# Attention stage: SyncE's orders for the fold of the cross-attention weights stand one pair's step ahead

## The chip, the cores and the metric

The kernel runs on all 8 cores of one Trainium2 chip. Each core computes one of the eight batch rows from start to end, and no core waits for another. The metric is the device time of the slowest core in microseconds (us).

## What is computed

A trunk of two layers over 2048 positions of width 1024. Layer 0 mixes a gated delta rule with multi-head latent attention (4 heads, 128-query blocks, a block-causal mask); layer 1 is a gated linear recurrence. After each mixer stand a cross-attention of 4 heads into 256 memory tokens and a dense feed-forward network. The change touches the sweep of layer 0's latent attention, and beside it the preparation of the cross-attention weights:

```python
# latent attention, for each block of 128 queries
s = (q_nope @ k_nope.T + q_pe @ k_pe.T) * MLA_SCALE
p = softmax(where(key_chunk <= q_chunk, s, -inf))
out_b = p @ v
# cross-attention of both layers
q = h @ wq;  k, v = split(mem_n @ wkv, 2)
o = softmax(q @ k.T * XA_HD**-0.5) @ v
return o @ wo
```

The memory tokens do not depend on `h`. So the kernel folds the weights once: A = wq times k transposed (the scores are then `h @ A`), and VW = v times wo. This fold is called the preparation here.

## The kernel before

**The sweep.** It has 64 units, one for each head and query block. They are taken in pairs: a pair's step `s` (from -1 to 33) handles one large and one small block of one head. In step `s` TensorE (PE) computes the scores of units 2s+2 and 2s+3 and multiplies the probabilities of units 2s-2 and 2s-1 with the values. VectorE (DVE) takes the maxima of units 2s+2 and 2s+3, ScalarE (ACT) their exponentials (tile `P`). SyncE (SP) orders a DMA that transposes `P` into `PT`. The `PT` ordered in step `s` is read by PE in step `s+2`. A buffer of `P` and one of `PT` are used again two steps later.

**The preparation.** It runs four times, p = 0 to 3, once for each half of each layer's cross-attention weights, inside the sweep. Its 80 pieces of PE work are given out by the table `PREP_AT`: with K0 and K1 in step 8p+1, V0 and V1 in 8p+2, nothing in 8p+3, A0 to A2 in 8p+4, A3 to A5 in 8p+5, A6, A7 and W0 in 8p+6, W1 to W3 in 8p+7, W4 to W7 in 8p+8. Each piece waits until ACT or DVE has copied the piece ahead of it out of its PSUM bank. The pieces share SBUF buffers, which gives this order of transfers:

1. GpSimd (POOL) loads the key half of `xa_wkv` into `W1`, once the last fold stored from `W1` (`fast`) has landed. K0 waits for it.
2. POOL loads the value half into `W2`, once PE is through with W7 of the last preparation. V0 waits for it.
3. POOL loads `xa_wq` into `W1`, once PE is through with K1, and `xa_wo` into `W2`, once PE is through with V1.
4. SP orders the turn: one DMA that transposes `W1` into `WT`. It waits for `xa_wq` and for the store of the last `WT` (`fvst`). A0 waits for the turn.
5. The folded A pieces go to `W1`, and SP orders their store to `fold_a` in HBM. The folded W pieces go to `WT`, and SP orders their store to `fold_v`.

In every row of a trace below, `W` is `W1` or `W2`.

**SP's order.** SP takes its list one by one and waits where an order isn't yet allowed. `at_sp` writes it: in each step first the two transposes `PT<-P` (each waits for its exponentials), then in every fourth step two transposes `mixT<-ob`, then the preparation's orders of that step. The lines in the trace are those of helpers: L169 is a transposing DMA and L172 a plain DMA of SP, L164 a DMA that POOL orders, L100 every matmul, L116 an ACT activation, L119 a copy by ACT, L141 a copy by DVE, and L92 a wait.

Of the kernel before, what the change touches and what calls it, by code (L numbers as in the profile page):

```python
# [599 lines left out]
PREP_STEP = {n: s for s, ns in PREP_AT.items() for n in ns}  # L600
PREP_LAST = {(s[0], s[1]): n for n, s in enumerate(PREP)}
# [20 lines left out]
def prep_sp_mem(k, f):  # L622
    sp = k.sp
    sp.dma(f["mgain"], k.dram["mem_norm"].partition_broadcast(128)).then_inc(k.landed("mgain"), 16)
    for t in range(2):
        sp.dma(f["memt"][t], k.dram["mem"][t * 128:(t + 1) * 128, :]).then_inc(k.landed("memt%d" % t), 16)
    for t in range(2):
        sp.wait_ge("mh", t)
        sp.dma_t(f["memT"][:, :, t * 128:(t + 1) * 128], f["mh"][t]).then_inc(k.landed("memT", t), 16)


def prep_sp_turn(k, f, p):
    sp = k.sp
    sp.wait_ge("ldq", p)
    if p:
        sp.wait_ge("fvst", p - 1)
    sp.dma_t(f["WTq"], f["W1"][:, :, :].rearrange("p a b -> p (a b)")).then_inc(k.landed("wqT", p), 16)
# [7 lines left out]
def prep_sp_store(k, f, p, which):  # L645
    sp = k.sp
    l, hf = p // 2, p % 2
    prep_done(sp, PREP_LAST[(p, which)])
    if which == "A":
        sp.dma(k.fa[l].rearrange("p (c n) -> p c n", n=D)[:, :, hf * 512:(hf + 1) * 512], f["W1"][:, :, :]).then_inc(  # L650
            k.landed("fast", p), 16)
    else:
        sp.dma(k.fv[l][:, hf * 4 * D:(hf + 1) * 4 * D], f["WT"][:, :, :].rearrange("p c n -> p (c n)")).then_inc(
            k.landed("fvst", p), 16)
# [1114 lines left out]
def halves(i):  # L1769

    nk = (i + 1) * 128
    return [(0, nk)] if nk <= 1024 else [(0, 1024), (1024, nk)]
# [9 lines left out]
def at_sp(k, f):  # L1782
    sp = k.sp
    sp.wait_ge("krd", 3)
    sp.dma(f["kr"][64:128, :], f["kr"][0:64, :]).then_inc(k.landed("krc"), 16)
    sp.wait_ge("qrd", 3)
    sp.wait_ge("pj", 23)
    for h in range(4):
        for i in range(2):
            p0 = 64 * (h % 2) + 32 * i  # L1790
            sp.dma(f["qr"][h // 2][p0:p0 + 32, :], f["qo"][i][32 * h:32 * h + 32, :]).then_inc(k.landed("qrc", h, i), 16)
    prep_sp_mem(k, f["prep"])
    sp.wait_ge("qrc", 3, 1)
    for s in range(-1, 34):
        for n in (2 * s + 2, 2 * s + 3):
            if n < 64:
                h, i, r = UNITS[n]
                b = n // 2 % 2
                sp.wait_ge("aP", n, len(halves(i)) - 1)
                if n >= 4:  # L1800
                    sp.wait_ge("apv", n - 4)
                sp.dma_t(f["PT"][r][b][:, 0:i + 1, :], f["P"][r][b][:, 0:(i + 1) * 128]).then_inc(
                    k.landed("aPT%d%d" % (r, b), n), 16)
        for n in (2 * s - 2, 2 * s - 1):
            at_sp_out(k, f, n)
        for p in range(4):
            if s == 8 * p + 3:
                prep_sp_turn(k, f["prep"], p)
            if s == PREP_STEP[PREP_LAST[(p, "A")]] + 1:
                prep_sp_store(k, f["prep"], p, "A")  # L1810
            if s == PREP_STEP[PREP_LAST[(p, "W")]] + 1:
                prep_sp_store(k, f["prep"], p, "W")


def at_sp_out(k, f, n):

    if n < 0 or n >= 64 or UNITS[n][0] != 3:
        return
    h, i, r = UNITS[n]
    j = n // 8 % 2  # L1820
    k.sp.wait_ge("aoc", n)
    k.sp.dma_t(f["mixT"][:, 4:8, i * 128:(i + 1) * 128], f["obs"][r][j][:, :, :].rearrange("p h d -> p (h d)")).then_inc(
        k.landed("amx%d%d" % (r, j), n), 16)
# [932 lines left out]
def mixer0(k):  # L2756
    f = l0_map(k)
    g = gd_map(k, f)
    k.ca = ca_map(k, f["mix_top"])
    l0_sp(k, f)  # L2760
    at_sp(k, f)
    gd_sp(k, g)
    l0_pool(k, f)
    at_pool(k, f)
    gd_pool(k, g)
    l0_pe(k, f)
    at_pe(k, f)
    gd_pe(k, g)
    l0_act(k, f)
    at_act(k, f)  # L2770
    gd_act(k, g)
    l0_dve(k, f)
    at_dve(k, f)
    gd_dve(k, g)
    w_o = k.dram["e_w_out"][0].rearrange("(kc kp) n -> kp kc n", kp=128)
    return mix_out_xattn(k, 0, MT, f["mixT"], k.ca, w_o, None,
                         lambda i: [("gmx0", 14), ("gmx1", 15), ("don", 15), ("hSb", 15)])
# [94 lines left out]
```

## Time and profile before

| what | us |
|---|---|
| median of 3 runs (2996.91 to 3011.71) | 3002.18 |
| the profiled execution, its own time | 2996.93 |
| its span on the slowest core | 2995.9 |
| the eight cores' spans | 2971.7 to 2995.9 |
| the sweep with the preparation, from its first transpose to its last fold store | about 388 to 712 of the span |

The profiled execution lies 5.25 us below the median. Its span is the time from the first to the last instruction of the slowest core, and 1.0 us of its own time lies around it. PE is busy in 70% of the span.

### The profile page before, as it was taken

What the parts mean: (1) busy time and instruction counts of PE and PEld (TensorE: products, weight loads), DVE (VectorE), ACT (ScalarE), POOL (GpSimd) and SP (SyncE); (2) the same over time, 40 slices, a digit from 0 to 9 for tenths busy, and PEclk for the clock granted to TensorE, in tenths of its full rate; (3) what the DMA queues carried; (4) which work ended last, traced back from release to release, by engine and by line L of the source; (5) the groups of instructions that cost most, each with busy time, mean ns of one, the idle gap of its engine ahead of it and who ended that gap; (6) DMA issues with size and microseconds to landing.
All of it is one profiled execution on the core that took longest, in us unless ns stands there. A gap on an engine that the chain in (4) does not pass through costs nothing.

```text
span 2995.9 us, 31890 instructions; the slowest of 8 cores (2971.7 to 2995.9 us)
## 1 busy us (share of the span) xinstructions
PE 2093.6 (70%) x10909; PEld 1000.4 (33%) x10909; DVE 1235.4 (41%) x1714; ACT 990.3 (33%) x1940; POOL 483.0 (16%) x334
## 2 busy tenths in 40 slices
PE   1777566663555458855998998765419845997998
PEld 0322233332444333322443443322103312443443
DVE  3666544433444436761231111447726761221211
ACT  1564233432333334431121111556625531121111
POOL 0000000000222213330112103002113330112102
PEclk9998778875667569977999999787659977998999
DMA  8111289874122352257523630301042256624631
GB/s 151 43 45 31 46 142 166 149 144 112 32 49 50 61 191 53 43 88 115 71 43 49 79 43 14 44 7 15 0 109 41 43 98 105 78 39 96 84 43 57
DMA packets 410859, 214.64 MB, mean 72 GB/s; under 512 B 268998, under 2 KB 390024, under 8 KB 409548
## 3 DMA queue, kind: packets, MB, share of 16 engines
q0 software_dynamic: 130976, 90.20, 21.5%
q1 hardware_dynamic: 279724, 122.40, 18.4%
q8 instruction: 90, 1.47, 0.2%
q14 instruction: 69, 0.57, 0.1%
HBM read 219.99 MB, written 16.96 MB: 79 GB/s over the span
## 4 chain that ended last, share of the span: by engine, by line
PE 48%; DVE 17%; DMA 12%; ACT 8%; issue 8%; SPq 6%; POOL 1%; DVEq 0%; ACTq 0%; POOLq 0%
PE ps L100 48%; SPq L169 5%; DVE xc L136 4%; DMA hT<-hb 2%; ACT junk L116 2%; ACT P L116 2%; DVE hb L136 2%; DVE mx L147 1%; DVE tm L136 1%; DVE nb L131 1%; DMA W<-xa_wkv 1%; DMA Td<-Y 1%; DVE A L153 1%; DMA wout<-o_w_out 1%; DMA PT<-P 1%
## 5 line engine op out<-in xcount | busy, mean ns | idle before, releaser
L100 PE MATMUL ps<-hT,wg 128*128 128x512 bf16 x1408 | 339.1, 384 | 122.4 <-DMA hT<-hb 92.3
L127 DVE TENSOR_TENSOR actT<-tmp,ps 128x512 bf16<-128x512 f32 x176 | 121.1, 688 | 558.3 <-PE ps L100 519.6
L100 PE MATMUL ps<-hT,wu 128*128 128x512 bf16 x1408 | 334.1, 380 | 0.0
L100 PE MATMUL ps<-wout,actT 128*128 128x512 bf16 x1408 | 304.5, 379 | 4.0 <-DVE actT L127 4.0
L116 ACT ACTIVATE tmp<-ps 128x512 f32<-128x512 f32 x176 | 105.1, 597 | 487.8 <-PE ps L100 487.7
L100 PEld LDWEIGHTS ps<-hT,wg 128*128 128x128 bf16 x1408 | 138.8, 99 | 293.2 <-issue 130.9
L116 ACT ACTIVATE junk<-ps 128x1024 bf16<-128x1024 f32 x96 | 98.1, 1022 | 339.7 <-PE ps L100 339.7
L100 PEld LDWEIGHTS ps<-wout,actT 128*128 128x128 bf16 x1408 | 137.5, 98 | 171.0 <-issue 5.8
L100 PEld LDWEIGHTS ps<-hT,wu 128*128 128x128 bf16 x1408 | 138.4, 98 | 168.3 <-issue 3.8
L100 PE MATMUL ps<-fVW,PT 128*128 128x512 bf16 x512 | 121.1, 392 | 51.1 <-DMA PT<-P 51.1
L100 PE MATMUL ps<-fA,xhT 128*128 128x512 bf16 x512 | 120.7, 391 | 37.0 <-ACT P L116 33.4
L158 POOL TENSOR_TENSOR x_sb<-x_sb,tmp 128x1024 f32<-128x1024 f32 x32 | 85.5, 2673 | 347.2 <-DVE tmp L136 347.2
L136 DVE SCALAR_TENSOR_TENSOR tmp<-ps,prs,fg 128x1024 f32<-128x1024 f32 x32 | 41.1, 1284 | 243.2 <-ACT prs L116 243.2
L147 DVE TENSOR_REDUCE amx<-ps 128x1 f32<-128x1024 f32 (+7 forms) x96 | 85.5, 910 | 115.1 <-PE ps L100 113.9
L164 POOL DMA_DIRECT2D wg<-ffn_w_in x44 | 38.8, 882 | 537.2 <-PE ps L100 537.2
L116 ACT ACT_TABLE_LOAD x49 | 62.9, 1283 | 179.9 <-PE ps L100 135.2
L136 DVE SCALAR_TENSOR_TENSOR xc<-ps,pcolc,xc 128x509 f32<-128x509 f32 (+1 forms) x180 | 113.2, 643 | 17.0 <-ACT xc L116 3.0
L116 ACT ACTIVATE P<-ps,nb 128x256 bf16<-128x256 f32 x128 | 59.0, 473 | 182.2 <-DVE nb L131 182.2
L100 PE MATMUL ps<-hT,wqkv 128*128 128x512 bf16 (+1 forms) x480 | 94.4, 346 | 29.7 <-DVE xc L136 23.5
L158 POOL TENSOR_TENSOR x_sb<-x_sb,ty 128x1024 f32<-128x1024 f32 x32 | 80.3, 2510 | 194.7 <-DVE ty L136 194.7
L100 PE MATMUL ps<-wout,mT 128*128 128x512 bf16 x256 | 66.0, 417 | 59.9 <-DMA wout<-o_w_out 52.0
L158 POOL TENSOR_TENSOR x_sb<-x_sb,tm 128x1024 f32<-128x1024 f32 x32 | 75.0, 2344 | 180.3 <-DVE tm L136 180.3
(277 smaller groups left out, 3352.2 us busy)
## 6 DMA issues: line engine op xcount, KB each, us to landing
wg<-ffn_w_in POOLq DMA_DIRECT2D x44, 512.0 KB, 6.1
wu<-ffn_w_in POOLq DMA_DIRECT2D x44, 512.0 KB, 7.9
wout<-ffn_w_out POOLq DMA_DIRECT2D x4, 2816.0 KB, 29.3
xs<-x SPq DMA_DIRECT2D x16, 512.0 KB, 4.8
W<-xa_wkv POOLq DMA_DIRECT2D x8, 1024.0 KB, 13.0
x_sb<-x SPq DMA_DIRECT2D x8, 1024.0 KB, 17.3
y<-x_sb SPq DMA_DIRECT2D x4, 2048.0 KB, 8.2
W<-xa_wq POOLq DMA_DIRECT2D x4, 1024.0 KB, 12.0
```

Source lines behind the costliest of these rows:

```text
L100: ins = self.h.matmul(out, a, b, start=(start and i == 0), stop=(stop and i == n - 1))
L116: return self.h.activation(out=out, in_=in_, func=func, **kw)
L127: return self.h.tensor_tensor(out=out, in0=in0, in1=in1, op=op)
L131: return self.h.tensor_scalar(out=out, in0=in0, scalar1=s1, scalar2=None, op0=op0)
L136: return self.h.scalar_tensor_tensor(out=out, in0=in0, scalar=scalar, in1=in1, op0=op0, op1=op1)
L147: return self.h.tensor_reduce(out=out, in_=in_, axis=AX.X, op=op)
L153: return self.h.tensor_tensor_scan(out=out, data0=d0, data1=d1, initial=init, op0=ALU.mult, op1=ALU.add)
L158: return self.h.tensor_tensor(out=out, in0=in0, in1=in1, op=op)
L164: return self.h.dma_start(out=out, in_=in_)
L169: return self.h.dma_start_transpose(out=out, in_=in_)
```

## The change

The three conditions that place the preparation's orders in SP's list each name a step earlier. The turn goes from step 8p+3 to 8p+2, the store of the folded A from 8p+7 to 8p+6, the store of the folded W from 8p+9 to 8p+8. All waits on semaphores stay as they are, and so do the lists of the four other engines.

```diff
         for n in (2 * s - 2, 2 * s - 1):
             at_sp_out(k, f, n)
         for p in range(4):
-            if s == 8 * p + 3:
+            if s == 8 * p + 2:
                 prep_sp_turn(k, f["prep"], p)
-            if s == PREP_STEP[PREP_LAST[(p, "A")]] + 1:
+            if s == PREP_STEP[PREP_LAST[(p, "A")]]:
                 prep_sp_store(k, f["prep"], p, "A")
-            if s == PREP_STEP[PREP_LAST[(p, "W")]] + 1:
+            if s == PREP_STEP[PREP_LAST[(p, "W")]]:
                 prep_sp_store(k, f["prep"], p, "W")
```

This is a piece of the difference in SP's list, in steps 6 to 10, around the two stores of preparation 0 (`fold_a`, `fold_v`). A line with + is its place now, a line with - its place before. `PT_109` and `PT_110` are the two buffers of the large blocks, `PT_113` and `PT_114` those of the small ones.

```order
 L169 DMA_TRANSPOSE PT_114<-P_112 128x7x128
+L172 DMA fold_a<-W_118 1024x1x512
 L169 DMA_TRANSPOSE PT_109<-P_107 128x14x128
 L169 DMA_TRANSPOSE PT_113<-P_111 128x6x128
-L172 DMA fold_a<-W_118 1024x1x512
 L169 DMA_TRANSPOSE PT_110<-P_108 128x14x128
 L169 DMA_TRANSPOSE PT_114<-P_112 128x6x128
 L169 DMA_TRANSPOSE mixT<-ob_121 128x4x128
 L169 DMA_TRANSPOSE mixT<-ob_122 128x4x128
+L172 DMA fold_v<-WT 128x4096
 L169 DMA_TRANSPOSE PT_109<-P_107 128x14x128
 L169 DMA_TRANSPOSE PT_113<-P_111 128x6x128
```

Each store has passed the two transposes of one step. The store of `fold_v` now directly follows the transposes of step 8.

The next piece of SP's list is the turn of preparation 1 (`WT<-W_118`), in steps 9 to 12; the step to which each pair of transposes belongs can be counted from the piece above.

```order
-L172 DMA fold_v<-WT 128x4096
 L169 DMA_TRANSPOSE PT_110<-P_108 128x14x128
 L169 DMA_TRANSPOSE PT_114<-P_112 128x6x128
+L169 DMA_TRANSPOSE WT<-W_118 128x32x128
 L169 DMA_TRANSPOSE PT_109<-P_107 128x13x128
 L169 DMA_TRANSPOSE PT_113<-P_111 128x5x128
-L169 DMA_TRANSPOSE WT<-W_118 128x32x128
```

The turn has passed the two transposes of step 11. The same moves repeat in the other preparations. Of the last one only the turn changes place: behind its last `PT<-P` no transpose is left for the store of `fold_a` to pass, and the last store of `fold_v` stays behind the last `mixT<-ob`.

## Rows read from the trace of the kernel before

**Rows 1.** The page: the span.

```profile
span 2995.9 us, 31890 instructions; the slowest of 8 cores (2971.7 to 2995.9 us)
```

**Rows 2.** Busy time by stretch: engines with counts, PEclk, DMA share, GB/s.

```profile
438.00:475.00 37.00, 32.29 (x224) 16.22 (x224) 21.37 (x40) 23.40 (x50) 0.00 (x0) 0.94 0.62 119
475.00:487.00 12.00, 2.20 (x10) 0.97 (x10) 2.82 (x7) 0.00 (x0) 1.75 (x2) 0.70 1.13 171
487.00:524.00 37.00, 22.43 (x167) 13.77 (x166) 12.44 (x26) 11.59 (x26) 1.63 (x2) 0.78 0.97 185
```

**Rows 3.** What PE waited for, 384 to 730: us, times, longest.

```profile
PE ps L100 <- DMA WT<-W: 48.4, 4, 14.1
PE ps L100 <- DMA W<-xa_wkv: 32.1, 3, 11.3
PE ps L100 <- DMA PT<-P: 11.5, 7, 2.8
```

**Rows 4.** The chain that ended last, preparation 1: start, us, what.

```profile
457.44 0.70 DVE W L141
...
468.70 6.30 DMA fold_a<-W
...
475.52 10.84 DMA W<-xa_wkv
486.37 0.14 issue
486.50 7.30 PE ps L100 x51
...
493.87 5.05 SPq L169
...
501.72 0.53 SPq L172
...
502.41 7.95 SPq L169
...
510.51 2.83 SPq L169
...
513.49 1.48 SPq L169
...
516.90 6.69 DMA WT<-W
```

**Rows 5.** SP's transposes ahead of the first and third A store.

```profile
458.35 3.64 SPq L169 DMA_TRANSPOSE PT<-P  x2
...
621.26 2.90 SPq L169 DMA_TRANSPOSE PT<-P  x2
```

**Rows 6.** The same chain at the third A store, and at turns 0 and 3.

```profile
426.85 1.22 SPq L169
...
432.00 6.72 DMA WT<-W
...
629.38 5.98 DMA fold_a<-W
...
667.55 2.71 SPq L169
...
676.13 6.72 DMA WT<-W
```

**Rows 7.** DVE's last copy of preparation 0 (W7), in order of time.

```profile
474.40 0.69 DVE L141 CAST WT<-ps 128x512 bf16<-128x512 f32 x1 [2.82 <-PE ps L100]
```

**Rows 8.** Landing of the load of `xa_wq` in preparation 1 (ordered 493.6).

```profile
L164 POOL DMA_DIRECT2D W<-xa_wq x1: 873/873/873, 493.6 to 493.6; - x1
...
DMA to landing us min/median/max: 9.9/9.9/9.9
```

**Rows 9.** The loads of `xa_wkv` in preparation 0, their landing; SP beside them.

```profile
L164 POOL DMA_DIRECT2D W<-xa_wkv x2: 893/905/917, 386.8 to 387.8; - x2
...
DMA to landing us min/median/max: 11.4/14.6/17.8
...
388.09 10.22 SPq L169
```

**Rows 10.** PE in order of time: K0, K1, and a product with values.

```profile
486.50 3.57 PE L100 MATMUL ps<-memT,W 128*128 128x256 bf16 x16 [9.80 <-DMA W<-xa_wkv]
...
491.10 1.91 PE L100 MATMUL ps<-memT,W 128*128 128x256 bf16 x16
...
533.05 1.17 PE L100 MATMUL ps<-V,PT 128*128 128x128 bf16 x18
```

## The prediction

> **What bounds the kernel now.** I read the views in this order: the page, the busy time by stretch, PE's waits, the chain that ended last, and then single orders. The kernel's time is the span of one core [rows 1], and the four preparations lie one behind the other in its first quarter. The busy time by stretch shows two kinds of stretch. In 438 to 475 PE works for 32.3 of 37 us and the DMA engines are at 0.62 of their time. In 475 to 487 PE works for 2.2 of 12 us, in 487 to 524 for 22.4 of 37, and the DMA share is 1.13 and 0.97 [rows 2]. So PE and its partners bound the A and W pieces, and transfers bound the K and V pieces and the start of A.
>
> PE's waits name those transfers. It waits three times for the load of `xa_wkv` (32.1 us in all, call it the K wait) and four times for the turn (48.4 us, the A wait) [rows 3]. Together that is 80.5 us, and more than that the change can't take from these two waits.
>
> The chain of preparation 1 shows what each wait hangs on [rows 4]. The folded A pieces are finished at 458.1 (DVE, 457.44 + 0.70). The store `fold_a` is ordered only at 468.70 and takes 6.30 us. The load of `xa_wkv` follows at 475.52 and takes 10.84 us, and K0 starts at 486.50. Then SP is on the chain from 493.87: two transposes, the store `fold_v` at 501.72, two more at 502.41 and 510.51, two more from 513.49, and at 516.90 the turn, 6.69 us. Both times the chain goes through SP's list, and what stands ahead there is a pair of `PT<-P` that PE needs later than it needs the turn.
>
> **The change, part by part.**
>
> *The store of A.* It now follows the transposes of step 8p+6. These end at 458.35 + 3.64 = 461.99 in the first case and at 621.26 + 2.90 = 624.16 in the third [rows 5], against stores at 468.70 [rows 4] and 629.38 [rows 6]. The store is 6.7 us earlier in the first and 5.2 us in the third; I take the mean, 6.0, for the second. Its own condition doesn't hold it, since the last A piece is copied at 458.1. The load of `xa_wkv` waits for nothing but this store. The K waits are on average 32.1 / 3 = 10.7 us, so each is long enough to give all of that back. The sum is 17.9 us. The fourth store has nobody behind it.
>
> *The turn.* It now follows the transposes of step 8p+2. In preparation 0 these end at 426.85 + 1.22 = 428.07 and the turn stood at 432.00: 3.9 us. In preparation 3 they end at 670.26 and the turn stood at 676.13: 5.9 us [rows 6]. In preparation 1 they end at 513.34 and the turn stood at 516.90: 3.6 us [rows 4]. For preparation 2 I take the mean of its neighbours, 4.7. The sum is 18.1 us. The turn also waits for `xa_wq`, which landed at 493.6 + 9.9 = 503.5 [rows 8], 9.8 us ahead of the turn's new place; both move by the same amount with K1. It waits for `fold_v` of the preparation before, which is ordered a step earlier too.
>
> *What now stands behind the turn.* The two transposes of step 8p+3 are ordered about 5 us later, since a turn keeps SP that long (the chain shows the whole 6.7 us to its landing). PE reads them in step 8p+5. In preparation 1 that is at 533.05 [rows 10], 533.05 - 516.90 = 16.2 us behind the order of the turn. Order of the turn, 6.7 us, and two transposes of 1.5 us with some 3 to 4 us to land come to about 13. This is hidden, by 3 us; without that cover it would cost what it lacks.
>
> *The store of W.* It now follows step 8p+8. W7 is copied at 474.40 + 0.69 = 475.1 [rows 7], when SP is still at that step's own transposes, so SP does not stand still for it. The order itself is 0.53 us [rows 4]. Its megabyte leaves the crowded stretch between K1 and the turn and goes to the time of the K wait, ahead of the transposes of step 8p+9. Nothing waits for it but the turn. I cost it at nothing, with two bounds. Below: the transpose right behind the old store took 7.95 us to order and an unhindered one 1.48 [rows 4], so up to 6.5 us in each of three preparations (19.4 us) could come back. Above: the same 6.5 us could be lost at its new place, if the transposes of step 8p+9 stand behind it. I take the middle, since the store only moves from one crowded stretch to another.
>
> *What the earlier load meets.* Before, the load of `xa_wkv` in preparation 1 had only the small `mixT` transposes beside it. Now it has the two `PT<-P` of step 8p+8 too. Preparation 0 shows that case: the first load landed after 11.4 us against 10.84, but the transpose beside it kept SP for 10.22 us [rows 4, 9]. So the load loses 0.6 us, three times: 1.8 us. SP's delay there falls into the K wait, and step 8p+9's transposes only come 7.4 us behind K0 (493.87 - 486.50).
>
> *TensorE's clock.* K0's 16 matmuls took 3.57 us and K1's, alike, 1.91 [rows 10]. The granted clock was 0.70 in 475 to 487 [rows 2], a mixture of the levels 1.2 and 2.4 GHz, and it had fallen while PE stood idle in the K wait. A shorter wait may keep the upper level. That is worth up to 1.7 us in each of seven waits, 12 us. I take nothing for it, as a remaining wait of 4 to 10 us still is a wait.
>
> The sum is 17.9 + 18.1 - 1.8 = 34.2 us. From the profiled execution's own time, 2996.93, that gives 2962.7; the median of the runs lies 5.3 us higher, so I forecast **2968 us**. Everything behind the sweep starts when its last pieces are done, so the gain is carried to the end.
>
> **A second way to the same sum.** In preparation 1 the DMA engines are full from 475 to 524 [rows 2]. That stretch now starts 6.7 us earlier. It loses the two transposes of step 11 and takes in the two of step 8, which cancel. What is left to win is idle time within it: 0.03 of 37 us on the average, but about 3 us around 491 to 494, when the loads had landed and the next was ordered at 493.6; the store of `fold_v` can fill it. This gives 6.7 + 3 = 9.7 us, and the first sum has 6.7 + 3.6 - 0.6 = 9.7 for the same preparation.
>
> The Trainium skill speaks against a full gain here: its page "DMA: Bandwidth & Descriptors", section "Queues, rings and completion order", says that each DMA engine goes round the queues that have work, a packet of each at a time. By that rule the order on SP's list takes no work from the 16 engines, and an order put ahead beside a load only shares them. The trace agrees so far as it shows a transpose that kept SP for 10.22 us beside two loads. The forecast would then be that of the first rival below.
>
> **The rivals.**
>
> *A. The engines are full, and the head start of the K wait is spent before the turn.* The transposes of step 8 and `fold_v` crowd the loads, and the turn comes no earlier than its own two passed transposes make it. For it speaks the share of 1.13 and 0.97, against it the idle 3 us. The gain is the turn's 18.1 us: 2984 us.
>
> *B. Nothing that can be measured.* The turn is held by another condition, for example by `fold_v` that lands late, and the K wait moves into a V wait, because the load of the values depends on W7, which hardly moves. Against it: that load stands right behind the first one and landed ahead of its use. Gain 0 to 15 us: about 2994.
>
> *C. Slower.* The place is SP between the store of A and the turn. A transpose beside a load kept it 10.22 us instead of 1.5 [rows 4, 9], 8.7 more. If both transposes of step 8, both of step 10 and the turn are each stretched so, that is 5 x 8.7 = 43 us in a preparation, less the 10.7 us of the K wait in which SP stands idle anyway: the turn is ordered 32 us later where 10 are won, so 22 us are lost in each of three, and the time is 3063 at the worst. It decides from a stretch of 10 us per preparation on. Against it speaks that the loads end: a preparation has 4 loads of 1 MB as before, and no more transposes than before can stand beside them. The mild case, a third of the 22 us, gives 3002 + 22 = 3024, and that is its time.
>
> *D. More than forecast.* `fold_v` out of the crowded stretch brings its 6.5 us, and the clock stays up after shorter waits. 34 + 10 to 25: 2950.
>
> **How the numbers follow.** Forecast 0.66 (2957 to 2979 on its own), A 0.16, B 0.05, C 0.04, D 0.09. To leave out no more than 2 in 10 the range must take in D and most of A: 2948 to 2987. A change of 0.5%, 15 us, is about what this measurement can tell from none. Faster by more than that: the forecast, D and most of A (2984 is 18 us below), 0.88. Within: B and the rest of A, 0.09. Slower: 0.03.
>
> **What would show it.** In the changed kernel `fold_a` is ordered right behind the transposes of step 8p+6, and PE's wait for `xa_wkv` is 32.1 - 16 = about 16 us over three. The wait for the turn falls from 48.4 to about 30. PE's wait for `PT<-P` stays near 11.5 us. The load of `xa_wkv` takes 11 to 12 us. The stretch from K0 to the landing of the turn, 37.1 us in preparation 1, is 3 to 4 us shorter. The prediction is wrong if the load of `xa_wkv` takes as much longer as it starts earlier, if the turn still waits for something when its place in the list has come, or if PE stands before a `PT` that is now behind the turn.

## The result, and the profile after

The changed kernel is faster: the ratio of its time to that of the kernel before is 0.9924, with a 95% interval of 0.9896 to 0.9953. On 3002 us that is 23 us (14 to 31), where 34 were forecast. The medians are 2984.37 and 3002.18 us over seven runs each; executions in which four or eight cores ran at a clearly lower clock are in these medians and not in the ratio, and for the one profiled execution of that kind below (turn ahead, outputs later) the sweep and the waits are the means of the four other cores. The profiled execution took 2973.16 us.

The page of the changed kernel begins with its span, on core 1:

```profile
span 2972.1 us, 31890 instructions; the slowest of 8 cores (2941.6 to 2972.1 us)
```

Two slowest cores of two executions are a poor pair for a difference of 20 us. So the experiments are also read by the length of the **sweep**: from the order of the first `PT<-P` to the order of the last `fold_v`, on each of the eight cores. Before it took 318.5 to 330.2 us, mean 325.1. After it took 290.8 to 311.8, mean 302.6. The difference, 22.5 us, is most of the gain: the spans of the eight cores are shorter by 26.2 us on the average, and from the last `fold_v` to the end a core takes 2273 us before and 2270 after.

What PE waited for, 384 to 700 us, in total, times and longest, stands against [rows 3]:

```profile
PE ps L100 <- DMA PT<-P: 33.1, 7, 10.7
PE ps L100 <- DMA W<-xa_wkv: 17.1, 5, 7.4
PE ps L100 <- DMA WT<-W: 16.5, 4, 7.2
```

The wait for the turn fell by 31.9 us and that for `xa_wkv` by 15.0. But PE now waits 33.1 us for `PT`, 21.6 more than before. Part of the head start was handed on as a new wait. The five waits for `xa_wkv` are also a sign: three are K0's, and two are V0's for the value half, which never had to wait before.

Preparation 1 shows where it goes. These are SP's orders in order of time; the store of A stands right behind the transposes of step 6:

```profile
455.88 2.23 SPq L169 DMA_TRANSPOSE PT<-P  x1
458.21 0.63 SPq L172 DMA_DIRECT2D fold_a<-W  x1
```

And this is the chain that ended last, over the same stretch as [rows 4]:

```profile
467.57 4.44 SPq L169
...
472.16 2.84 SPq L169
...
475.10 4.54 SPq L169
...
479.74 3.60 SPq L169
...
483.44 0.52 SPq L172
...
484.12 12.82 SPq L169
...
497.09 3.52 SPq L169
...
500.76 10.81 SPq L169
...
511.71 1.20 SPq L169
...
513.06 6.95 DMA WT<-W
```

The chain no longer goes through `fold_a` and the load of `xa_wkv`. From 467.57 to the turn it is SP's list. The two transposes of step 8 take 4.44 and 2.84 us to order, the small `mixT` ones 4.54 and 3.60, where 1.2 is usual. The store of W stands at 483.44. The first transpose of step 9, right behind it, keeps SP for 12.82 us, the first of step 10 for 10.81. The turn comes at 513.06. Before, it came at 516.90, on another core [rows 4].

On this core the loads slowed down as well. These are the value half of `xa_wkv` (ordered 470.6) and `xa_wq` (ordered 482.8), each with its time to landing:

```profile
L164 POOL DMA_DIRECT2D W<-xa_wkv x1: 873/873/873, 470.6 to 470.6; - x1
...
DMA to landing us min/median/max: 18.1/18.1/18.1
```

```profile
L164 POOL DMA_DIRECT2D W<-xa_wq x1: 873/873/873, 482.8 to 482.8; - x1
...
DMA to landing us min/median/max: 18.1/18.1/18.1
```

`xa_wq` took 9.9 us before [rows 8]. As means of the cores it took 10.4, 13.6 and 15.6 us in preparations 1, 2 and 3 before and 17.7, 17.8 and 12.5 after. The value half took 15.0 us before and 15.1 after, over all three.

The busy time by stretch gives the traffic (columns as in [rows 2]; the last two are the DMA share and GB/s). The share adds up the times of the packets, so it passes 1 where packets of one engine overlap. First the changed kernel, core 1:

```profile
484.00:492.00 8.00, 4.92 (x22) 2.81 (x22) 2.81 (x6) 0.15 (x1) 0.00 (x0) 0.70 1.52 87
492.00:500.00 8.00, 8.00 (x56) 4.25 (x53) 3.83 (x8) 4.20 (x9) 0.75 (x1) 0.87 1.16 259
465.00:520.00 55.00, 35.56 (x206) 18.55 (x205) 17.97 (x37) 15.84 (x35) 3.38 (x4) 0.67 1.23 162
```

Then the kernel before, core 3:

```profile
488.00:490.00 2.00, 2.00 (x11) 1.31 (x9) 0.00 (x0) 0.00 (x0) 0.00 (x0) 0.50 1.24 208
512.00:524.00 12.00, 0.27 (x2) 0.24 (x3) 0.00 (x0) 0.00 (x0) 0.00 (x0) 0.50 1.00 190
475.00:524.00 49.00, 24.63 (x175) 14.73 (x175) 15.25 (x33) 11.59 (x26) 3.38 (x4) 0.76 1.01 182
```

From 488 to 490 before, only a load was in flight, at 208 GB/s, and from 512 to 524 almost only transposes, at 190. From 484 to 492 after, loads, the W store and transposes were in flight together and 87 GB/s were moved, but 259 in the 8 us behind it, so a short stretch says little. The last row of each group covers the whole way from the load of the key half to the landing of the turn, and both hold 8.92 MB. Before they took 49 us, after 55. So on these cores the same bytes took longer when they were mixed otherwise.

That isn't so everywhere. This table has the time from the order of the load of the key half to the start of A0, on the eight cores:

| preparation | before us (mean) | after us (mean) | forecast change | measured change |
|---|---|---|---|---|
| 1 | 48.1 to 50.4 (49.3) | 46.3 to 62.8 (53.8) | -3.0 | +4.5 |
| 2 | 48.4 to 50.5 (49.5) | 44.2 to 56.9 (50.2) | -4.1 | +0.7 |
| 3 | 45.7 to 48.1 (47.0) | 38.8 to 44.3 (41.1) | -5.3 | -5.9 |

The forecast column is the prediction's own: the turn's gain less the 0.6 us of the load. Preparations 1 and 2 miss it by 7.5 and 4.8 us, and preparation 3 beats it by 0.6. The sum, 11.7 us, is the difference between 34.2 and 22.5. Over all 24 stretches the engines moved 170 GB/s before and 176 after, at shares of 1.00 and 1.21; single stretches had 160 to 182 before and 144 to 205 after. So mixing did not lower the mean rate. It made packets take longer and the stretches unequal.

A difference between the preparations stands in POOL's orders. The load of the value half waits for W7 and so doesn't move ahead with the load of the key half. Preparation 1, before on core 3 and after on core 1:

```profile
475.52 1.75 POOL L164 DMA_DIRECT2D W<-xa_wkv  x2 [58.90 <-DMA fold_a<-W]
...
465.11 0.89 POOL L164 DMA_DIRECT2D W<-xa_wkv  x1 [50.28 <-DMA fold_a<-W]
470.60 0.87 POOL L164 DMA_DIRECT2D W<-xa_wkv  x1 [4.61 <-PE ps L100]
482.80 0.87 POOL L164 DMA_DIRECT2D W<-xa_wq  x1 [11.33 <-PE ps L100]
```

Before, the second load stood 0.9 us behind the first and landed 2 us ahead of the order of `xa_wq`. After, it stands 6.2, 5.4 and 3.1 us behind in preparations 1, 2 and 3, and lands 4.5 and 3.8 us behind that order in the first two and 0.4 ahead of it in the third, as means. The two preparations that lost time are the two in which these loads came to overlap. No run changes this overlap alone, so it stays a likely part of the cause and isn't shown.

PE's new wait in preparation 1 stands in front of a product with the values, in step 11:

```profile
508.84 1.65 PE L100 MATMUL ps<-V,PT 128*128 128x128 bf16 x14 [8.40 <-DMA PT<-P]
```

### The profile page after: what moved, and what is told of

It is laid out like the page before. It is cut to its first block, busy times and chain, and to the rows that moved or that the text cites. A ratio compares the mean times of both kernels' runs of the same rounds, so it can differ in the third digit from the quotient of the medians.

```text
span 2972.1 us, 31890 instructions; the slowest of 8 cores (2941.6 to 2972.1 us)
## 1 busy us (share of the span) xinstructions
PE 2108.0 (71%) x10909; PEld 1009.2 (34%) x10909; DVE 1236.0 (42%) x1714; ACT 990.7 (33%) x1940; POOL 483.0 (16%) x334
## 4 chain that ended last, share of the span: by engine, by line
PE 48%; DVE 17%; DMA 11%; ACT 9%; issue 8%; SPq 6%; POOL 1%; DVEq 0%; ACTq 0%; POOLq 0%
PE ps L100 48%; SPq L169 6%; DVE xc L136 4%; DMA hT<-hb 3%; ACT junk L116 2%; ACT P L116 2%; DVE hb L136 2%; DVE tm L136 1%; DVE mx L147 1%; DVE nb L131 1%; DVE A L153 1%; DMA WT<-W 1%; DMA Td<-Y 1%; DMA PT<-P 1%; DMA wout<-o_w_out 1%
## 5 line engine op out<-in xcount | busy, mean ns | idle before, releaser
L100 PE MATMUL ps<-fA,xhT 128*128 128x512 bf16 x512 | 122.8, 395 | 37.0 <-ACT P L116 33.1
L136 DVE SCALAR_TENSOR_TENSOR tmp<-ps,prs,fg 128x1024 f32<-128x1024 f32 x32 | 41.1, 1284 | 243.2 <-ACT prs L116 243.2
L164 POOL DMA_DIRECT2D wg<-ffn_w_in x44 | 38.8, 882 | 538.9 <-PE ps L100 538.9
L136 DVE SCALAR_TENSOR_TENSOR hb<-x_sb,rsp,g 128x1024 bf16<-128x1024 f32 x32 | 90.9, 2842 | 28.4 <-ACT rsp L116 28.4
## 6 DMA issues: line engine op xcount, KB each, us to landing
x_sb<-x SPq DMA_DIRECT2D x8, 1024.0 KB, 14.9
```

Source lines behind the costliest of these rows:

```text
L100: ins = self.h.matmul(out, a, b, start=(start and i == 0), stop=(stop and i == n - 1))
L136: return self.h.scalar_tensor_tensor(out=out, in0=in0, scalar=scalar, in1=in1, op0=op0, op1=op1)
L164: return self.h.dma_start(out=out, in_=in_)
```

## The experiments

Every sweep below is the mean over eight cores in one profiled execution; the ratio is that to the kernel before on the same chip, with its 95% interval. The last three columns are PE's waits within the sweep, mean over the cores.

| kernel | sweep us | ratio | xa_wkv | turn | PT |
|---|---|---|---|---|---|
| before | 325.1 | 1 | 28.9 | 52.3 | 9.8 |
| the change | 302.6 | 0.9924 (0.9896 to 0.9953) | 13.5 | 20.3 | 29.5 |
| the change, again | 302.0 | 0.9936 (0.9895 to 0.9977) | 14.7 | 21.7 | 26.9 |
| turn only | 314.0 | 0.9951 (0.9932 to 0.9970) | 29.4 | 36.4 | 12.2 |
| A store only | 320.8 | 0.9956 (0.9932 to 0.9979) | 15.0 | 49.4 | 19.0 |
| W store only | 318.7 | 0.9999 (0.9980 to 1.0019) | 29.5 | 41.5 | 10.9 |
| turn and A store | 301.2 | 0.9954 (0.9928 to 0.9981) | 14.9 | 38.2 | 8.8 |
| the change, W store ordered by ACT | 309.7 | 0.9930 (0.9893 to 0.9968) | 30.9 | 28.6 | 12.4 |
| the change, short V load | 284.3 | 0.9847 (0.9773 to 0.9921) | 9.8 | 27.3 | 12.3 |
| before, short V load | 326.1 | 0.9990 (0.9965 to 1.0015) | 28.6 | 51.7 | 11.0 |
| the change, turn ahead of its step | 289.3 | 0.9853 (0.9800 to 0.9907) | 12.8 | 9.2 | 29.5 |
| before, turn ahead of its step | 309.7 | 0.9908 (0.9873 to 0.9943) | 30.1 | 26.4 | 16.4 |
| turn ahead, outputs later | 292.9 | 0.9868 (0.9841 to 0.9895) | 17.5 | 20.7 | 11.1 |

**The turn alone.** Of the change's three edits only this one:

```diff
-            if s == 8 * p + 3:
+            if s == 8 * p + 2:
                 prep_sp_turn(k, f["prep"], p)
```

> Only the turn stands a step ahead; both stores stay in their old places. The sweep (first PT transpose to last fold_v store, mean over the eight cores) took 325.1 us before and 302.6 after. Theory F says that the 12 us missing from the forecast 34 are lost because the store of W now stands in SP's list ahead of the transposes of step 8p+9. Theory L says that they are lost because the loads, which start earlier, now run beside the transposes of steps 8 to 10 and hold them. Here neither acts, so both expect the turn's own 16 to 18 us: sweep 307 to 309, ratio about 0.994, PE's wait for the turn down from about 52 us to about 35, its wait for xa_wkv unchanged near 29.

The wait for the turn fell by 15.9 us as expected, that for `PT` rose by 2.4, and the sweep is 11.1 us shorter, where 16 to 18 were expected. The ratio agrees with the expectation within its interval. The turn's order is worth most of its price, not all.

**The A store alone.**

```diff
-            if s == PREP_STEP[PREP_LAST[(p, "A")]] + 1:
+            if s == PREP_STEP[PREP_LAST[(p, "A")]]:
                 prep_sp_store(k, f["prep"], p, "A")
```

> Only the store of A stands a step ahead. PE's wait for xa_wkv should fall from about 29 us to about 12 under both theories. Theory F expects that the 16 to 18 us reach the end of the sweep: 307 to 309 us, ratio about 0.994. Theory L expects that the transposes of steps 8 to 10 are now held by the loads and PE's wait for PT or for the turn grows by half of it or more: sweep 316 to 320, ratio about 0.997.

The wait for `xa_wkv` fell by 13.9 us, as both theories had it. Of that, 9.2 us came back as a wait for `PT`, and the sweep is only 4.3 us shorter. The order of the store works, and much of what it wins is lost behind it, without the W store's having moved. That speaks for L by the sweep. The cores differ widely here, 305 to 343 us, so 4.3 is a rough figure; the ratio has a gain of 13 us, with 6 to 20 in its interval, which holds both theories' numbers.

**The W store alone.** The third edit by itself:

```diff
-            if s == PREP_STEP[PREP_LAST[(p, "W")]] + 1:
+            if s == PREP_STEP[PREP_LAST[(p, "W")]]:
                 prep_sp_store(k, f["prep"], p, "W")
```

> Only the store of W stands a step ahead. The wait for xa_wkv stays, so SP stands idle for some 15 us after it has ordered this store, and the store can drain there. Theory F then expects no loss from it here, since the transposes of step 8p+9 come later than the store's landing: sweep 320 to 327, the best case from taking the store out of the stretch between K1 and the turn. A loss here of over 3 us would say that the store slows the load itself. Theory L expects 325, no change. Ratio 0.998 to 1.001.

The wait for the turn fell by 10.8 us and the sweep by 6.4: taken out of the crowded stretch between K1 and the turn, the store frees it. PE's wait for `xa_wkv` didn't grow (29.5 against 28.9), though the value half, which PE needs later, took 18.3 us to land where it was 15.0. The ratio shows no gain; 6.4 us of 3000 is just outside its interval, 0.9980 to 1.0019. The sweep of 318.7 lies 1.3 us below theory F's range and 6 below theory L's 325.

**Turn and A store, W store in its old place.**

> The turn and the store of A stand a step ahead; the store of W stays in its old place behind the transposes of step 8p+9. This is the change without the edit that theory F blames. Theory F expects the forecast's full gain of about 34 us: sweep 288 to 294, ratio about 0.988, PE's wait for PT back near 10 us from about 30. Theory L expects about what the whole change gave: sweep 300 to 305, ratio about 0.992, PE's wait for PT 25 to 35.

The wait for `PT` is back at 8.8 us as theory F said, and the sweep is 301.2, as theory L said. The 18 us went to the wait for the turn instead (38.2 against 20.3). So F names the place of the new wait rightly and not its cause. By the sweep, the sum is the same wherever the W store stands. By the ratio the gain here is 14 us (6 to 22); the interval holds neither L's 24 us nor F's 36 and lies nearer to L's.

**The W store ordered by ScalarE,** out of SP's queue. The helper waits for the last two W copies and orders the store with `act.dma`:

```diff
+        for p in range(4):
+            if s == PREP_STEP[PREP_LAST[(p, "W")]]:
+                prep_act_store(k, f["prep"], p)
```

> The whole change, but the store of W is ordered by ScalarE at the end of its step 8p+8, so it is out of SP's list and queue. So far: sweep 325.1 us before, 302.6 with the change, 301.2 with the turn and the A store alone. Theory O (order) says that the missing gain is lost because transposes stand behind something in SP's own queue: then PE's wait for PT falls to about 10 us without the turn's wait growing, sweep about 290, ratio 0.988. Theory M (mixing) says that loads and transposes beside each other make the DMA engines slower in all, whoever orders them: then the sweep stays at 299 to 306 and the wait only changes its name, ratio about 0.993.

The sweep is longer than both expected, 309.7 us; the ratio, 0.9930, is that of the whole change. ScalarE orders the store earlier than SP did (in preparation 1 some 7 us behind the load of the key half, SP 17 us behind it), and it runs beside both halves of `xa_wkv`. The value half took 16.8 to 26.1 us to land in preparation 1, 21.1 as a mean, where it was 15.6 with the store in SP's list. The longest is on core 6:

```profile
L164 POOL DMA_DIRECT2D W<-xa_wkv x1: 873/873/873, 475.3 to 475.3; - x1
...
DMA to landing us min/median/max: 26.1/26.1/26.1
```

The wait for `xa_wkv`, K0's and V0's together, rose from 13.5 to 30.9 us. Theory O's 290 us and 0.988 are not met: taking the store out of SP's queue doesn't bring the missing gain back. As the store also comes 10 us earlier, counted from that load, this run doesn't tell queue and time apart. The Trainium skill's page "DMA: Bandwidth & Descriptors", section "Issuing engines are not separate DMA queues", says that transfers share the same 16 engines whoever orders them. The trace agrees: a store that ScalarE ordered made a load that POOL ordered land after 21.1 us and not 15.6.

**The change with a short load of the value half.** The load brings 64 of 512 columns in preparations 1 to 3:

```diff
-        pool.dma(f["W2"][:, :, :], wkv[:, :, D + hf * 512:D + (hf + 1) * 512]).then_inc(k.landed("ldv", p), 16)
+        n = 64 if p else 512
+        pool.dma(f["W2"][:, :, 0:n], wkv[:, :, D + hf * 512:D + hf * 512 + n]).then_inc(k.landed("ldv", p), 16)
```

> The whole change, and the load of the value half of xa_wkv brings only 64 of its 512 columns in preparations 1 to 3 (the folded values are then not the reference's). That load is not in SP's queue. Before, it ran in a stretch without transposes; with the change it runs beside the four transposes of step 8p+8 and the W store. Theory M expects that its absence frees both: sweep 278 to 288, a gain over the whole change of 15 to 25 us, and the loads of xa_wq back near 11 us from 14 to 24. Theory O expects a gain of up to 5 us, from V0's wait for that load alone: 297 to 302.

18.3 us shorter than the change, the wait for `PT` back from 29.5 to 12.3 us, as theory M said. `xa_wq` lands after 11.0 us in preparation 1, where it took 17.7. On core 6 the first load below is the short one and the second `xa_wq`:

```profile
L164 POOL DMA_DIRECT2D W<-xa_wkv x1: 876/876/876, 473.0 to 473.0; - x1
...
DMA to landing us min/median/max: 8.7/8.7/8.7
...
DMA to landing us min/median/max: 12.5/12.5/12.5
```

**The kernel before with the same short load.** The edit is the same.

> The kernel before with the same shortened load of the value half in preparations 1 to 3 (the folded values are then not the reference's). It is the measure for the run with the change: there the load lands ahead of its use and hardly anything runs beside it. Both theories expect 0 to 6 us: sweep 319 to 325, ratio 0.998 to 1.0. If it gains as much as under the change, the load's cost has nothing to do with the transposes beside it.

No gain: 326.1 us against 325.1, ratio 0.9990. The same 0.9 MB less in each of three preparations is worth nothing where it runs right beside the key half, ahead of the order of `xa_wq`, and 18 us where it stands further back, beside the transposes of steps 8 and 9. So the cost of the value half hangs on its place. This pair is the strongest evidence that what is beside a load matters. It doesn't show that mixing lowers the rate. With the change, 0.92 MB less at the mean rate of 176 GB/s is 5.2 us, 15.7 in three preparations, and that alone is most of the 18.3; the rate hardly moved, to 181. Before, the stretch from the key half's order to A0 kept its length (49.2 us against 48.6) and the rate fell from 170 to 150. An equally good reading of the pair is then that bytes bound this stretch under the change and did not before.

**The turn ahead of its step.** The whole change, and the turn moved further, in front of the two transposes of step 8p+2:

```diff
     for s in range(-1, 34):
+        for p in range(4):
+            if s == 8 * p + 2:
+                prep_sp_turn(k, f["prep"], p)
         for n in (2 * s + 2, 2 * s + 3):
...
-            if s == 8 * p + 2:
-                prep_sp_turn(k, f["prep"], p)
```

> The whole change, and the turn stands ahead of the two transposes of step 8p+2, not behind them. It then waits for xa_wq itself. PE reads those two transposes in step 8p+4, behind A0 and A1. Theory O expects that the turn comes up to 10 us earlier in each preparation and that the wait for it vanishes: sweep 285 to 292. Theory M expects that the turn then runs beside the load of xa_wo and is held by it, and that the transposes behind it come late: sweep 298 to 306, PE's wait for PT above 30 us.

Of the kernels with the full computation it has the shortest sweep, 289.3 us, and the lowest ratio, 0.9853 (44 us). The wait for the turn is 9.2 us. Here theory O's number held and M's didn't: the turn did run beside the load of `xa_wo`, and it paid all the same, since the transposes of step 8p+2 aren't needed before A0. M's wait for `PT` held (29.5). The chain of core 0 shows both at once:

```profile
478.64 3.66 SPq L169
...
482.39 0.53 SPq L172
...
483.08 28.29 DMA PT<-P
511.37 0.24 issue
511.62 15.82 PE ps L100 x84
```

A transpose of step 9 needs 28.29 us to land, and from there PE runs through 84 matmuls, past A0 at once. So both the order and what is in flight beside it set the time.

**The kernel before with the turn ahead of its step.**

> The kernel before, with the turn ahead of the two transposes of step 8p+2 and both stores in their old places. Sweeps so far: 325.1 us before, 314.0 with the turn behind those transposes, 302.6 with the whole change, 289.3 with the whole change and the turn ahead. Theory M (loads and transposes beside each other lower the rate of the DMA engines) has no extra mixing here: the loads of xa_wkv still run almost alone, and the step to the place ahead should bring at least as much as under the change, 10 to 14 us: sweep 300 to 304, ratio about 0.992. If it brings under 5 us, the turn's place ahead pays only together with the early store of W, whose landing the turn waits for: sweep 309 to 314.

309.7 us, between the two. The further step is worth 4.3 us here (314.0 to 309.7) and 13.3 under the change (302.6 to 289.3). That misses the first expectation (300 to 304) and meets the second, under 5 us and 309 to 314. The trace shows the reason: in each of the 24 later turns, SP orders the turn 0.1 to 0.6 us after the store of `fold_v` has landed. With the W store in its old place the turn waits for its landing.

**The turn ahead, and two `mixT` transposes of steps 8, 16 and 24 four steps later.**

> The change with the turn ahead of its step (sweep 289.3 us, ratio 0.985), and the two transposes mixT<-ob of steps 8, 16 and 24 put off by four steps, out of the time of the loads of xa_wkv. Theory M expects that fewer transposes beside those loads bring 3 to 9 us over three preparations: sweep 280 to 287, ratio 0.982 to 0.984. Theory O (only what stands ahead in SP's queue counts) expects at most the 2.5 us that they keep SP, and only where SP is late: 286 to 290.

292.9 us, and the ratio is the same as without it within the intervals (0.9868 against 0.9853). Theory M's 3 to 9 us didn't appear. The wait for `PT` fell from 29.5 to 11.1 us, but that for the turn rose from 9.2 to 20.7 and that for `xa_wkv` by 5. The wait changed its name once more. So the number of transposes beside the loads, taken alone, doesn't tell the cost.

**The change once more.**

> The whole change once more, beside the two others on one chip. It shows how much the mean sweep of the eight cores differs between executions: 302.6 us in the first. Under both theories 299 to 306 us and a ratio of 0.990 to 0.994. A sweep outside of that would say that the differences of 5 us between the single edits can't be read from one execution.

302.0 us against 302.6, and the ratio 0.9936. The mean sweep of eight cores repeats within 1 us here.

## Why the prediction was right, and where it was not

The time, 2984 us, lies within 2948 to 2987, the direction was right and the gain is two thirds of the forecast. Its interval, 14 to 31 us, leaves out the forecast's 34 and takes in the 18 of the first rival. That the median is this rival's number to the microsecond is luck: the ratio has 23 us. By step:

- **The store of A, 17.9 us.** The order moved as worked out, and PE's wait for `xa_wkv` fell by 15.4 us (16 forecast). Its part that reaches the end is smaller: alone 4.3 us of the sweep, on top of the turn 12.8 (314.0 to 301.2).
- **The turn, 18.1 us.** Alone it brought 11.1 us. The wait for it fell by 15.9.
- **What stands behind the turn.** Costed at nothing, since it is hidden by 3 us. With the turn alone the wait for `PT` was 12.2 against 9.8, so the cover lacked at most some 2 us.
- **The store of W, costed at nothing.** In the whole change right by the sweep: 302.6 with it, 301.2 without. Alone it is worth 6.4 us of the sweep, where the place it goes to isn't crowded. That fits the reason given, that it only goes from one crowded stretch to another.
- **What the earlier load meets, 1.8 us.** This is the term that failed. I priced only the first load, and that one lost nothing: it landed in 9.3 to 11.9 us, 10.2 as a mean, and in 10.6 before. The load of the value half I took as standing right behind it, in rival B. It does not: it waits for W7, stands 3 to 6 us behind, runs beside the transposes of step 8p+8 and the W store and into the load of `xa_wq`, which took 17.7 us in place of 10.4 in preparation 1. I also wrote that SP's delay falls into the K wait. On core 1 SP was through with step 8's transposes only at 483.34, 8.3 us behind the start of K0. The stretch from K0 to the landing of the turn, 37.1 us before and forecast 3 to 4 shorter, was 45.0 there. Transposes of step 9 then landed as late as 24.5 us. Beyond the 1.8 us priced, 11.7 us are missing (34.2 forecast, 22.5 measured), and the table places them in this stretch. The 18 us of the short load is more than what is missing, as bytes that aren't moved also save time by themselves.
- **The second way to the sum** took the DMA work between the load and the turn as fixed, and idle time within it as free to be filled. In preparation 1 the same 8.92 MB took 49 us on one core before and 55 on another after. Both ways left this out, so their agreement at 9.7 us proved nothing.
- **The wait for `PT` stays near 11.5 us**: wrong, 29.5 as a mean of the cores. It is where the lost gain shows. The prediction looked for a late `PT` behind the turn; the ones that PE waited for in preparation 1 are those of step 9, ahead of it.
- **Rival A** had the place of the loss, the engines between the K wait and the turn, in two preparations of three. It held that the turn's two passed transposes are all that is left. The table says otherwise: what is left are the earlier starts, and the turn's gain in preparation 3. Its own sum of 18 us is within the interval.
- **Rival C**'s worst case is 3063 us from the profiled execution, where the other rivals start from the median of 3002; from there it is 3068. Nothing hangs on it.
- **TensorE's clock, taken at nothing.** Not told apart: no run changed it alone. In the two long rows above the granted clock is 0.76 before and 0.67 after, so on these cores the shorter wait did not keep the upper level.

Settled by runs: that the orders shorten their two waits, that what is missing from the sum is lost between the key half's order and A0 in preparations 1 and 2, and that the value half's load costs time there under the change and not before. Open: whether it costs it because mixed transfers go slower, because the engines have no room left for its bytes, or because it overlaps the load of `xa_wq`; and why it hits some cores and not others. In one execution of the A store alone two cores took 342 and 343 us and two others 305. The value half landed in 12.8 us on core 3 and 19.2 on core 1, with the same orders. What the cores share was not tried.

## What to carry to other kernels

When an order is moved ahead, look also at what it releases: a load that starts earlier runs beside something else, and a load whose own condition hasn't moved is now out of step with it. Do not treat a stretch with a full DMA share as a sum of work that is conserved; look at the bytes and GB/s beside the share, over the whole stretch and on all cores. If a queue is in order and PE needs one transfer before another, put it there in that order, as the turn ahead of the transposes (0.9853) shows, even beside a load.

## What the runs showed of the hardware

- A load alone moved 208 GB/s (2 us of it), transposes almost alone 190. Loads, stores and transposes together moved 8.92 MB at 182 GB/s on one core before and at 162 on another after.
- Over 24 stretches the mean rate was 170 GB/s before and 176 after, while the DMA share rose from 1.00 to 1.21.
- The 1 MB load of the value half landed after 15.0 us as a mean before, 15.1 with the change, 18.3 with the W store alone ahead and 20.3 with a W store that ScalarE ordered.
- A transpose of 14 blocks kept SP for 12.82 us and landed after 24.5 in such a stretch, and one in another run landed after 28.29; in an emptier stretch one of 13 blocks took 1.48 to order [rows 4].
- The sweep differs between the cores of one execution by 12 us before and by 20 to 38 in the two executions of the change, with the A store alone, with turn and A store, and with the turn ahead of its step. Core 3 took 290.8 us in one execution of the change and 312.0 in the other.
